# The causal mask of stick-breaking attention: VectorE's scan instead of mask matmuls on TensorE

## The edit

The matmul with the mask is left out, and the scan's second operand, which was one element of ones repeated, becomes a row of 512 in PSUM bank 7. Its first 128 columns hold a 0/1 triangle with ones at masked places, the rest zeros. The step of the scan was P = (P_before x g) x 1 and is now P = max(P_before x g, mask). As P is never over 1 and starts at 1, the maximum with 1 puts P back to 1 at masked keys, and the maximum with 0 changes nothing. A row longer than 512 is scanned in two: the 512 elements nearest to the diagonal with the mask, and then the rest as before, with the last value of the first scan as its initial value. The second waits for the first through a semaphore.

```diff
@@ constants (GpSimd)
-        e.memset(t, 0.0).then_inc(s.q_odd, 1)
+        e.memset(t, 1.0).then_inc(s.q_odd, 1)
         e.wait_ge(s.q_odd, 6)
-        e.affine_select(t, t, pattern=[[-1, 128]], compare_op=ALU.is_gt, fill=NEG, base=0, channel_multiplier=1
+        e.affine_select(t, t, pattern=[[-1, 128]], compare_op=ALU.is_ge, fill=0.0, base=127, channel_multiplier=-1
                         ).then_inc(s.q_odd, 1)
         e.wait_ge(s.q_odd, 7)
-        e.tensor_copy(self.NEGm[:], t).then_inc(s.q_odd, 1)
+        e.tensor_copy(self.Mrev[:], t).then_inc(s.q_odd, 1)
@@ pe_sb, Z
             mm = e.matmul(pb[:, 0:w], self.sqT[H % 2][:, i * 128:(i + 1) * 128], self.skT[H % 2][:, k0:k0 + w], start=True,
-                          stop=not diag)
-            if diag:
-                mm = e.matmul(pb[:, w - 128:w], self.ident_b[:, :], self.NEGm[:, :], start=False, stop=True)
+                          stop=True)
             mm.then_inc(s.p_Z, 1)
@@ dve_sb
-        one = banks[7][:, 0:1]
+        mask, one = banks[7][:, :], banks[7][:, 0:1]
         e.wait_ge(s.d_ot, 32 * (b + 1))
-        e.memset(one, 1.0).then_inc(s.d_one, 1)
+        e.memset(mask[:, 128:512], 0.0).then_inc(s.d_one, 1)
+        e.tensor_copy(mask[:, 0:128], self.Mrev[:, :]).then_inc(s.d_one, 1)
 
         def scan(m):
             p = m % 8
             La = 128 * (16 - p)
             cut = len(chunks_of_pair(p)) - (p // 4 + 1)
-            for lo, hi, need in ((0, La, NCP * m + cut), (La, PW, NCP * m + NCP)):
-                row = self.P[m % NP][:, lo:hi][:, ::-1]
+            P = self.P[m % NP]
+            for k, (lo, hi, need) in enumerate(((0, La, NCP * m + cut), (La, PW, NCP * m + NCP))):
+                near = min(512, hi - lo)
+                row = P[:, hi - near:hi][:, ::-1]
                 e.wait_ge(s.a_g, need)
                 if m == 64 * b:
-                    e.wait_ge(s.d_one, b + 1)
-                e.tensor_tensor_scan(row, row, bass.AP(one.tensor, one.offset, [[512, 128], [0, hi - lo]]), 1.0, op0=ALU.mult,
-                                     op1=ALU.mult).then_inc(s.d_P, 1)
+                    e.wait_ge(s.d_one, 2 * (b + 1))
+                far = hi - near - lo
+                done = s.d_near if far else s.d_P
+                e.tensor_tensor_scan(row, row, mask[:, 0:near], 1.0, op0=ALU.mult, op1=ALU.max).then_inc(done, 1)
+                if far:
+                    e.wait_ge(s.d_near, 12 * (m // 8) + p + max(0, p - 4) + k + 1)
+                    row = P[:, lo:lo + far][:, ::-1]
+                    e.tensor_tensor_scan(row, row, bass.AP(one.tensor, one.offset, [[512, 128], [0, far]]),
+                                         P[:, lo + far:lo + far + 1], op0=ALU.mult, op1=ALU.mult).then_inc(s.d_P, 1)
```

More of the change, by code:

```diff
@@ L21 @@
 ODD_IN = 7184
-NEG = -30000.0
 QS = 128 ** -0.5
@@ L116, in alloc @@
         self.ident_b = sb("ident_b", [128, 128], BF16)
-        self.NEGm = sb("NEGm", [128, 128], BF16)
+        self.Mrev = sb("Mrev", [128, 128], BF16)
         self.ones_b = sb("ones_b", [128, 128], BF16)
@@ L303, in semaphores @@
         s.p_pc = sem("pe_piece"); s.a_pc = sem("act_piece"); s.d_one = sem("dve_ones"); s.q_one = sem("pool_ones")
-        s.p_Z = sem("pe_Z"); s.a_g = sem("act_g"); s.d_P = sem("dve_scan"); s.q_w = sem("pool_w")
+        s.p_Z = sem("pe_Z"); s.a_g = sem("act_g"); s.d_P = sem("dve_scan"); s.d_near = sem("dve_scan_near"); s.q_w = sem("pool_w")
         s.wt = [sem("wT_dma%d" % i) for i in range(3)]; s.p_sO = sem("pe_sbO"); s.p_sG = sem("pe_sb_gate")
```

## The computation

```python
def stick_breaking(q, k, v):
    B_, S, H, Dh = q.shape            # S = 2048, H = 8, Dh = 128
    scale = Dh ** -0.5
    outs = []
    for i in range(S // SB_QBLOCK):   # SB_QBLOCK = 128
        q0, q1 = i * SB_QBLOCK, (i + 1) * SB_QBLOCK
        z = jnp.einsum('bthd,bshd->bhts', q[:, q0:q1], k[:, :q1]).astype(jnp.float32) * scale
        strict = np.arange(q1)[None, :] < np.arange(q0, q1)[:, None]
        log_beta = jax.nn.log_sigmoid(z)
        log_1m = jnp.where(strict, jax.nn.log_sigmoid(-z), 0.0)
        after = lax.cumsum(log_1m, axis=3, reverse=True) - log_1m
        w = jnp.where(strict, jnp.exp(log_beta + after), 0.0)
        outs.append(jnp.einsum('bhts,bshd->bthd', w.astype(v.dtype), v[:, :q1]))
    return jnp.concatenate(outs, axis=1)
```

## The kernel as it stood

| | |
|---|---|
| timed, lowest of three runs | 2372.24 us |
| timed, all three runs | 2661.36, 2687.53, 2372.24 us |
| the profiled execution's own time | 2365.9 us |
| its span on the slowest core | 2364.4 us |
| TensorE busy | 2237.3 us (95%) |
| VectorE busy | 1441.8 us (61%) |
| ScalarE busy | 1167.0 us (49%) |
| GpSimd busy | 970.8 us (41%) |
| VectorE scans of the attention | 603.0 us in 256 |

### Its profile

The page is one execution under the profiler, slowest core; times in us unless marked ns, Lnnn a source line. Parts: engine busy times, 40 slices in busy tenths (PEclk is TensorE's granted clock), DMA queues, the critical chain, the costliest instruction groups (busy, mean ns, idle before and its releaser), DMA issues.

```text
span 2364.4 us, 47530 instructions; the slowest of 8 cores (2347.6 to 2364.4 us)
## 1 busy us (share of the span) xinstructions
PE 2237.3 (95%) x15760; PEld 1280.4 (54%) x15760; DVE 1441.8 (61%) x1585; ACT 1167.0 (49%) x2155; POOL 970.8 (41%) x729
## 2 busy tenths in 40 slices
PE   3699999999999999999999999899999999999898
PEld 1247644444764445666566666444566566666443
DVE  1886512357641235555689989457555598898624
ACT  2644312233431224676666666254667666666421
POOL 2510132110024212333588888412343488888600
PEclk8799999999999999999999999999999999999999
DMA  9566435857644573342577876964141387787943
GB/s 180 125 109 139 90 54 128 240 124 121 138 90 61 138 237 90 58 73 41 86 130 114 140 124 113 232 205 164 41 88 44 64 139 125 116 134 119 177 149 143
DMA packets 355257, 288.77 MB, mean 122 GB/s; under 512 B 290128, under 2 KB 306752, under 8 KB 355024
## 3 DMA queue, kind: packets, MB, share of 16 engines
q1 hardware_dynamic: 333408, 207.34, 37.3%
q0 software_dynamic: 21616, 78.39, 22.5%
HBM read 242.31 MB, written 50.33 MB: 124 GB/s over the span
## 4 chain that ended last, share of the span: by engine, by line
PE 79%; DMA 6%; issue 5%; DVE 4%; SPq 2%; ACT 2%; POOL 1%; DVEq 0%; ACTq 0%; POOLq 0%
PE bank L929 27%; PE bank L1354 10%; PE bank L1106 8%; PE bank L1117 7%; PE bank L1340 5%; PE bank L1026 5%; PE bank L1403 5%; PE bank L1386 4%; PE bank L1177 3%; SPq L776 2%; DMA arena<-arena 1%; DMA wr<-pool_waT 1%; DMA arena<-xs_scratch 1%; DMA arena<-x 1%; PE bank L907 1%
## 5 line engine op out<-in xcount | busy, mean ns | idle before, releaser
L2088 DVE TENSOR_TENSOR_SCAN arena<-arena,bank 128x2048 f32<-128x2048 f32 (+15 forms) x256 | 603.0, 2404 | 77.7 <-ACT arena L1732 77.7
L929 PE MATMUL bank<-hT,wr 128*128 128x512 bf16 x2560 | 576.8, 380 | 10.4 <-DVE sg L2013 6.2
L805 POOL TENSOR_TENSOR arena<-arena 128x2176 bf16<-128x2176 f32 x128 | 487.8, 3811 | 142.6 <-DVE arena L2088 133.6
L1732 ACT ACTIVATE arena<-bank 128x512 f32<-128x512 f32 (+3 forms) x640 | 337.3, 537 | 206.6 <-PE bank L1386 150.8
L929 PEld LDWEIGHTS bank<-hT,wr 128*128 128x128 bf16 x2560 | 247.4, 98 | 304.6 <-issue 21.6
L1354 PE MATMUL bank<-hT,wr 128*128 128x512 bf16 x1536 | 389.6, 379 | 3.0 <-ACT tt L1762 2.4
L1943 DVE SCALAR_TENSOR_TENSOR arena<-bank,abT,arena 128x512 f32<-128x512 f32 x120 | 89.8, 750 | 294.7 <-PE bank L1117 280.8
L1117 PE MATMUL bank<-yT,ow 128*128 128x512 bf16 x1024 | 231.5, 379 | 0.0
L1386 PE MATMUL bank<-arena 128*128 128x512 bf16 (+3 forms) x640 | 218.8, 349 | 10.6 <-ACT arena L1732 10.4
L1354 PEld LDWEIGHTS bank<-hT,wr 128*128 128x128 bf16 x1536 | 144.2, 98 | 155.2 <-issue 5.2
L1106 PE MATMUL bank<-arena,wr 128*128 128x512 bf16 x896 | 207.7, 381 | 0.0
(11 more groups left out here) (170 smaller groups left out, 3071.0 us busy)
## 6 DMA issues: line engine op xcount, KB each, us to landing
arena<-xs_scratch SPq DMA_DIRECT2D x57, 512.0 KB, 7.3
wr<-odd_in_w POOLq DMA_DIRECT2D x56, 512.0 KB, 8.6
arena<-x SPq DMA_DIRECT2D x48, 512.0 KB, 8.5
wr<-even_in_w POOLq DMA_DIRECT2D x32, 512.0 KB, 9.4
y_scratch<-yT SPq DMA_DIRECT2D x64, 256.0 KB, 3.8
xs_scratch<-arena SPq DMA_DIRECT2D x32, 512.0 KB, 4.4
arena<-y_scratch SPq DMA_DIRECT2D x28, 512.0 KB, 7.6
out<-arena SPq DMA_DIRECT2D x28, 512.0 KB, 2.9
```

The costliest lines, as they stand in the source:

```text
L805: e.tensor_tensor(self.w[m % 3], self.P[m % NP][:, 1:PW + 1], self.P[m % NP][:, 0:PW], op=ALU.subtract).then_inc(s.q_w, 1)
L929: mm = e.matmul(pb[:, :], w[:, kc, :], self.hT[:, kc, tg * 512:(tg + 1) * 512], start=(kc == 0), stop=(kc == 7))
L1732: e.activation(self.P[m % NP][:, base + k0:base + k0 + w], banks[G % 3][:, 0:w], AF.Sigmoid, scale=-QS).then_inc(s.a_g, 1)
L2088: e.tensor_tensor_scan(row, row, bass.AP(one.tensor, one.offset, [[512, 128], [0, hi - lo]]), 1.0, op0=ALU.mult, op1=ALU.mult).then_inc(s. ...
```

## Measured

The kernel now needs 0.54% more time.

With the mask in the scan the kernel takes 2385.66 us (median of 22 runs; before 2372.93 us, also 22); the ratio of after to before is 1.0054, with a 95% interval of 1.0028 to 1.0079. That is some 13 us more, not a gain. In some executions of any of these kernels the cores of one die show a lower granted clock and take longer; the ratios leave them out, and where there are too few others, the mean over the cores of those dies whose four granted clocks are all 0.981 or more, here called full-clock cores, is given (before: 2355 to 2357 us in three sessions).

The account below looks back on a forecast made before the run. TensorE, busy 99 of 100 us, set the pace; of at most 15 us gained, VectorE's 40 us of added split work, making it end last, would leave 0 to 8: 2370 us against 2372, within 2350 to 2402.

Parts of the forecast that it names:

- its two terms: Odd layer's attention: TensorE gains at most 15 us without mask matmuls; VectorE pays 40 us in all for split scans.
- The mask matmuls, 0.06 us each, at most 15 us: TensorE's chain in the odd layer's attention: taking out 256 matmuls gives at most 15 us, 0.9 us a head.
- Maximum for multiply, and a real mask row, at no cost: VectorE's scans: rate taken as unchanged with maximum and a real mask row, 2.10 ns an element plus 0.12 us a scan.
- A split costs 0.21 us: VectorE's scans longer than 512: 0.11 us by durations plus about 0.1 us wait, 12 a head, 2.5 us a head.
- its unfavourable case: VectorE's splits at 0.45 us each, with initial value read from memory, drain and semaphore: about 2408 us; no separate chance given.
- The two engines meet at 43 to 44 us a head: Odd layer's attention: VectorE goes from 41.2 to 43.7 us a head, TensorE from about 44 to 43.1; VectorE ends last.
- Where VectorE's lateness reaches TensorE: Three row buffers shared by ScalarE, VectorE and GpSimd: VectorE's jitter no longer hidden, little of the 15 us left.
- The strongest way to the other side: VectorE's splits at 0.45 us: 46.6 us a head, 35 to 40 us more over 16 heads, about 2408 us; no separate chance.

## Looking back

### Why the prediction was wrong

The forecast was no change: 2370 us against 2372, with the gain of the mask matmuls eaten by VectorE. The signs of its two terms were right (TensorE gains, VectorE pays), but the time moved by +0.54%, to a ratio of 1.0054 [1.0028, 1.0079], which the forecast had not. The step that failed is the size of a split, 0.21 us where 0.31 was measured; besides it, the path on which VectorE's lateness reaches TensorE was another than the one named.

**The main cause.** A head is one attention head of one sequence, 16 on each core, with 16 scans in VectorE's queue. The kernel got slower because 12 of these 16 scans were cut in two, and each such split takes 0.31 us of VectorE's time, for which TensorE then has to wait: with the splits alone, mask matmuls kept and no maximum, the kernel already took 1.0074 times its time before, and with the same scans uncoupled (constant initial value, no wait between them) 0.9973 times. Against it stand the 256 mask matmuls, which are worth a ratio of 0.9951 by themselves, left out of the kernel before.

**The mask matmuls, 0.06 us each, at most 15 us.** About right for the kernel before: left out alone they gave back 0.7 us a head (44.2 to 43.5) and 0.5%, some 12 us. But once the scans were split, leaving them out gave back only 0.28 us a head (44.90 to 44.62), as half of them then stand in a stretch where VectorE sets the pace.

**Maximum for multiply, and a real mask row, at no cost.** Right: 1.20 us for 512 elements, 1.19 before, and 1.20 as well with the splits alone and no maximum. The Trainium skill's page "DVE: opcode table, instruction layouts, handler registers and perf-mode slots", section "Datapath and trigger behaviour", says that the built-in scan runs at half throughput because of its feedback. The 2.10 ns an element of the traces, the same with either operation, agree with that at the 0.96 GHz that the Trainium skill's page "VectorE: DVE Perf Modes", section "Specifications", states: two cycles an element would be 2.08 ns, by an estimate from the two pages.

**A split costs 0.21 us.** This is the step that missed: it is 0.31, as the second half of a head shows, where eight splits turn 19.8 us of work into 22.26 without a wait for another engine. The prediction took 0.11 us for the second instruction, from adding durations, and 0.1 us for the wait, from idle time between dependent operations elsewhere. Measured, the second instruction costs only 0.02 us, as scans that don't depend on each other overlap by 0.08 us, which a sum of durations hides. The wait costs 0.23 us, that lost overlap among it, and the initial value read from memory 0.06 us, which the prediction had named only in its unfavourable case. What the missed size is worth was seen: with the second scan started from a constant a split costs 0.25 us, and the kernel took 1.0007 [0.9988, 1.0025] times its time before, the "no change" that was forecast.

**The two engines meet at 43 to 44 us a head.** VectorE's sum, 43.7 us a head, came out near the 43.3 measured by luck, as two errors cancel. Its base of 41.2 us adds durations that overlap and is 1.6 us too high (19.8 us for each half head; the row from which the prediction started, 90.4 us busy in 100, gives 40.0 for a head of 44.2). The splits are 1.2 us too low. The reading of the sums missed as well. TensorE needs no more than 43.2 us, which a head took with all of TensorE's work and the gate multiplies moved, and VectorE 19.8 + 19.8 + 12 x 0.31 = 43.3 us, yet a head took 44.6. Half heads tell why. Eight of the twelve splits fall into the half in which VectorE scans the last four of a head's eight pairs of rows: there VectorE ran for 22.26 us without waiting for another engine, and 8 mask matmuls put back into TensorE's queue did not move it by more than 0.01 us. In the other half, VectorE has 19.8 + 4 x 0.31 = 21.0 us of work but the half took 22.37 us, and there more work for TensorE did lengthen it, to 22.65 us. A mean over the head hides that each engine waits for the other in turn.

**Where VectorE's lateness reaches TensorE.** The prediction named the three row buffers that ScalarE, VectorE and GpSimd share. It was the gate multiplies behind the scans in VectorE's queue, which free the PSUM bank that TensorE writes next: the waits that the matmuls with the values had for them went from 8.5 to 27.8 us on the slowest cores. Moving just these multiplies ahead of the scans of one row, with the same work, brought a head from 44.6 or 44.8 us to 43.2 to 43.6, and the mean time of the cores whose die kept a granted clock of 0.981 or more from 2370.2 to 2348.2 us, below the 2355.3 of the kernel before. The same move in the kernel before gave 0.4 us a head.

**The strongest way to the other side** had 0.45 us a split, from initial value and semaphore, and 2408 us: the right mechanism, with a split half as large again as the one measured and a loss of 36 us in place of 13.

Open are the alternation of 44.6 and 45.0 us between the heads of the second sequence, and the slowest core's time of the changed kernel with the multiplies moved, for which there is no ratio. That the multiplies' place adds to the size of a split, and doesn't replace it as a cause, rests on both experiments together: either one alone undoes the loss.

### What to carry to other kernels

Price a split of an operation by the distance between starts in the trace, not by durations: independent operations of an engine overlap a little, and a wait on the one just ahead takes that overlap away and more (here 0.23 us), so an operation cut in two dependent parts costs most at the seam. Where two engines stand at 99% and 90%, compare their work stage by stage within the loop's period, because the work that is added may fall unevenly. And look for the small operation behind the lengthened ones in the same queue: it may be what the other engine waits for, and moving it may pay more than the change (here 1.1 to 1.4 us a head against 0.2 to 0.6).

### What the runs showed of the hardware

- A dependent scan on VectorE, behind a semaphore of the scan just before it, started 0.20 us later than one without the wait (1.31 against 1.11 us from start to start), and itself took 0.03 us longer. The Trainium skill's page "VectorE: DVE Perf Modes", section "The DRAIN you can't avoid", says of chained copies that "the semaphore costs nothing extra here". These scans differ from that by 0.20 us, and for them the measurement decides.
- An initial value per partition from memory cost a scan 0.06 us against a constant (3.414 and 3.354 us for 1536 elements).
- A matmul of 128 columns behind another into the same bank added 0.06 us to TensorE's chain, though its row shows a duration of 0.22 us. In one half of a head, leaving out eight of them gave 0.45 us, 0.056 us each; in the other half it gave 0.27.
- Scans on VectorE without a wait between them started 0.08 us before the end of the one ahead, so four scans with durations of 9.59 us together took 9.35.
